# Expert stage's edges and two orders in the mixers: a 16-column router, spare blocks on one token tile, a first tile normalised early

**Profiler page.** The page is one execution under the profiler, slowest core; times in us unless marked ns, Lnnn a source line. Parts: engine busy times, 40 slices in busy tenths (PEclk is TensorE's granted clock), DMA queues, the critical chain, the costliest instruction groups (busy, mean ns, idle before and its releaser), DMA issues.

```text
span 2336.8 us, 36851 instructions
## 1 busy us (share of the span) xinstructions
PE 2225.9 (95%) x14733; PEld 1947.8 (83%) x14733; DVE 1622.6 (69%) x2025; ACT 1352.6 (58%) x1855; POOL 61.4 (3%) x55
## 2 busy tenths in 40 slices
PE   7999989999999979999999998999999999998999
PEld 7978878889978968888888887888888889887887
DVE  4758677747658668888888887885577546465773
ACT  4526646535435647777777776566566355465652
POOL 0000040000000120000000000000000000000000
PEclk9999999999999979999999999999999999999999
DMA  8414357655424368999999998434366544343664
GB/s 248 145 56 137 114 171 197 183 187 155 124 88 129 120 205 281 335 327 327 325 333 324 339 336 286 154 127 150 104 176 183 197 153 136 130 147 102 191 188 144
DMA packets 439015, 452.90 MB, mean 194 GB/s; under 512 B 22688, under 2 KB 399776, under 8 KB 438736
## 3 DMA queue, kind: packets, MB, share of 16 engines
q1 hardware_dynamic: 436576, 443.30, 59.9%
q0 software_dynamic: 2288, 7.48, 1.0%
HBM read 449.67 MB, written 1.05 MB: 193 GB/s over the span
## 4 chain that ended last, share of the span: by engine, by line
PE 83%; DVE 9%; ACT 5%; issue 2%; DMA 0%; POOL 0%; SPq 0%; DVEq 0%; ACTq 0%
PE bank L969 12%; PE bank L1471 10%; PE bank L1343 9%; PE bank L1495 7%; PE bank L805 5%; PE bank L1346 5%; PE bank L1474 5%; PE bank L1137 4%; PE bank L808 3%; DVE WL L2405 2%; PE bank L1141 2%; PE bank L915 2%; ACT WH L1755 2%; PE bank L897 1%; PE bank L867 1%
## 5 line engine op out<-in xcount | busy, mean ns | idle before, releaser
L2405 DVE TENSOR_TENSOR WL<-RAW,WH 128x2048 fp32r<-128x2048 f32 (+1 forms) x311 | 707.0, 2275 | 346.5 <-ACT WH L1755 343.7
L1755 ACT ACTIVATE WH<-RAW 128x2048 fp32r<-128x2048 f32 (+1 forms) x311 | 587.9, 1891 | 166.9 <-PE bank L969 119.7
L1343 PE MATMUL bank<-XTB,WH 128*128 128x512 f32 x960 | 240.4, 392 | 0.0
L1343 PEld LDWEIGHTS bank<-XTB,WH 128*128 128x128 f32 x960 | 172.7, 189 | 30.9
L1471 PE MATMUL bank<-WH,XTB 128*128 128x512 f32 (+1 forms) x712 | 165.6, 376 | 0.5 <-DVE XTB L2968 0.5
L1137 PE MATMUL bank<-XTB,WH 128*128 128x256 f32 x1024 | 145.2, 292 | 1.9 <-ACT WH L1755 1.9
L1471 PEld LDWEIGHTS bank<-WH,XTB 128*128 128x128 f32 x712 | 122.8, 189 | 21.8 <-DVE XTB L2968 0.9
L1137 PEld LDWEIGHTS bank<-XTB,WH 128*128 128x128 f32 x1024 | 131.4, 195 | 9.2 <-issue 3.8
L1346 PEld LDWEIGHTS bank<-XTB,WL 128*128 128x128 f32 x960 | 131.0, 190 | 9.4
L1346 PE MATMUL bank<-XTB,WL 128*128 128x256 f32 x960 | 133.9, 282 | 0.0
L2405 DVE TENSOR_TENSOR XWL<-XRAW,WH 128x2048 fp32r<-128x2048 f32 (+1 forms) x53 | 116.9, 2209 | 22.5 <-ACT WH L1755 21.6
(11 more groups left out here) (508 smaller groups left out, 4213.1 us busy)
## 6 DMA issues: line engine op xcount, KB each, us to landing
RAW<-in_exp_w SPq DMA_DIRECT2D x204, 512.0 KB, 5.9
XRAW<-in_exp_w SPq DMA_DIRECT2D x148, 512.0 KB, 5.9
RAW<-in_w_in SPq DMA_DIRECT2D x106, 512.0 KB, 4.7
RAW<-in_ffn_w_gu SPq DMA_DIRECT2D x88, 512.0 KB, 4.9
RAW<-in_ffn_w SPq DMA_DIRECT2D x66, 512.0 KB, 4.4
RAW<-in_ffn_w_down SPq DMA_DIRECT2D x44, 512.0 KB, 4.0
RAW<-in_xa_w_kv SPq DMA_DIRECT2D x32, 512.0 KB, 4.5
RAW<-in_od_w_in SPq DMA_DIRECT2D x24, 512.0 KB, 4.1
```

Of the source, the lines that this page charges most:

```text
L1343: mm(dst[:, :], wh[:, k, e * P:(e + 1) * P], XTB[:, :, k, :], start=(k == 0), stop=False)
L1755: av(whi(u), raw(u), ACT.Copy).then_inc(sem("wh_ready"), 1)
L2405: v.tensor_tensor(wlo(u), raw(u), whi(u).bitcast(fp32), ALU.subtract).then_inc(sem("wl_ready"), 1)
```

**Timings so far.**

| what | value |
|---|---|
| device time, median of 3 | 2338.49 us (2337.41 to 2338.78) |
| the profiled execution, its span | 2338.56 us, 2336.8 us |
| PE busy | 2225.9 us (95%) |
| VectorE, ScalarE, GpSimd busy | 1622.6 us (69%), 1352.6 us (58%), 61.4 us (3%) |
| chain that ended last, by engine | PE 83%, DVE 9%, ACT 5%, issue 2% |
| 849.6 to 879.1 us (norm, router, selection): PE busy, granted clock | 21.46 of 29.50 us, 0.60 |
| 879.1 to 1449.6 us (the 11 blocks): PE busy | 566.79 of 570.50 us |
| 1454.1 to 1484.0 us (norms, start of ev): PE busy, granted clock | 20.55 of 29.90 us, 0.80 |

**Task.**

```python
# mixer: gated sum over four branches, then the output product
merged = sum(sigmoid(gate[b]) * (branch_out[b] @ w_branch[b]) for b in range(4))
x = layernorm(ALPHA * x + merged @ w_out)
# mixture of experts: 8 experts of width 1408, two per token, softmax over the two logits
logits = x @ router_w + router_b
val, idx = top_k(logits, 2);  w = softmax(val)
y = sum(w[j] * ((silu(x @ w1[idx[j]]) * (x @ w3[idx[j]])) @ w2[idx[j]]) for j in range(2))
x = layernorm(ALPHA * x + y)
# second block, even layer
h = rmsnorm(x, norm_mix[0]);  proj = h @ ev_w_in; ...
```

**Patch.**

- Router: the high and low halves of the router weight lie side by side as 16 stationary columns, and the token tile (high and low parts, 256 columns) moves past them: 8 matmuls for a tile in place of 24. The result is turned back, and its parts are added, by two small products for each tile.
- The count of tokens over 128 no longer comes ahead of the first selection. The weight splits of the first two units come after the router on ScalarE.
- Spare blocks gather from and scatter to the second token tile only.
- So the first token tile is complete after block 7. Its two norms are made beside block 8, its transposes beside the last block, and the next stage's first products on it stand ahead of the last scatter.
- Ring places in the expert stage are counted back from its end.
- Mixers: VectorE in place of GpSimd makes the last branch's addition for the first two of four pairs; the last gates of the recurrence come after the indexer's Relu on ScalarE.

```diff
-RAW_AT = [ring_place(u, RING, RING + 3) for u in range(len(PLACES))]
+    return (u - end + spare + end % ring) % wide if U0["moe"] <= u < end else u % ring
+RAW_AT = [ring_place(u, RING, RING + 3, 5) for u in range(len(PLACES))]
...
# PE, router
-                        for n, (x, w) in enumerate(((XTH, RWH), (XTH, RWL), (XTL, RWH))):
-                            for k in range(KT):
...
-                                last = mm(bank[0][:, t * NEXP:(t + 1) * NEXP], x[:, k, tt], w[:, k, :], ...)
+                        for k in range(KT):
+                            low_part("moe", t, k)
+                            last = mm(half(0)[0:2 * NEXP, t, :], RWS[:, k, :], XTB[:, :, k, t * P:(t + 1) * P], ...)
+                        last.then_inc(sem("router_psum"), 1)
+                    for t in range(NT):
+                        pe.wait_ge(sem("router_out"), t + 1)
+                        for x, pick in enumerate((PICK[0:2 * NEXP, :], ident[0:2 * NEXP, 0:NEXP])):
+                            last = mm(bank[6][:, t * NEXP:(t + 1) * NEXP], ESIL[0:2 * NEXP, t, x * P:(x + 1) * P], pick, ...)
...
# PE, spare blocks
+                def tiles_of(b):
+                    return range(NT) if b < NEXP else range(1, NT)
...
-                        for t in range(NT):          # gathered(b), slots(b), scattered(b)
+                        for t in tiles_of(b):
...
-                    pe.wait_ge(sem("y_low"), b + 1)
+                    pe.wait_ge(sem("y_high"), b + 1)
...
+                            if x is YL and t == tiles_of(b)[0]:
+                                pe.wait_ge(sem("y_low"), b + 1)
...
# PE, the seam to the next stage
+                        if i == 2 and b == NBLK - 1:
+                            transposed("ev", XM, 0)
-                scattered(NBLK - 1)
-                transposed("ev", XN, 0)
+                return final                         # final() is scattered(NBLK - 1)
-                first_tok("ev", u0, "ev", XN)
+                first_tok("ev", u0, "ev", XN, between=final)
...
                     high(g, 0)
+                    if g == 0 and between is not None:
+                        between()
...
# ACT
-                    gates(f"s{c}")
+                    if c < 3:
+                        gates(f"s{c}")
...
+                gates(f"s{NCH - 1}")
...
+                for t in range(NT):
+                    root("moe", t)
+                    xt_out("moe", t)
+                    tokens_high(t)
+                    act.wait_ge(sem("router_psum"), t + 1)
+                    av(ESIL[0:2 * NEXP, t, :], half(0)[0:2 * NEXP, t, :], ACT.Copy).then_inc(sem("router_out"), 1)
+                for i in range(2):
+                    split_high(u0 + i)
...
+                        if n == 12 and b == NEXP:
+                            av(TINY[:, 78:79], col("eps_rms"), ACT.Sqrt)
+                            root("ln_moe", 0)
+                        if n == 15 and b == NEXP:
+                            root("ev", 0)
...
+                        if n == 14 and b == NBLK - 1:
+                            xt_out("ev", 0, "norm_mix0")
# DVE, mixers
-                                    v.tensor_tensor(MTMP[:, j % 4, :, :], g, half(MERGE_BANKS[j % 4]), ALU.mult)\
-                                        .then_inc(sem("merge_taken"), 1)
+                                    signal(v.tensor_tensor(MTMP[:, j % 4, :, :], g, half(MERGE_BANKS[j % 4]), ALU.mult), "merge_taken")
+                                    if br == 3 and fp < 2:
+                                        dve.wait_ge(sem("merge_added"), 10 * L + fp + 3)
+                                        v.tensor_tensor(acc, MTMP[:, j % 4, :, :], acc, ALU.add).then_inc(sem("merged"), 1)
...
# DVE, the norms of the expert stage's end, in four parts
+            def moe_norm(t):
...
+                        if b == NEXP and n in (11, 12, 14, 16):
+                            next(tile0)
+                        if n == 15 and b == NBLK - 1:
+                            xt_low("ev", 0, "norm_mix0")
...
-            layer_norm(3, "moe", "ln_moe", U0["ev"])
+            for part, _ in enumerate(moe_norm(1)):
+                if part == 2:
+                    low(U0["ev"] + 1)
+            xt_low("ev", 1, "norm_mix0")
```

More of the change, by code:

```diff
@@ L173, with ring_place @@
 LOADS = {"kmix": len(KMIX_COLS), "tokw": len(TOK_COLS)}
-def ring_place(u, ring, wide):
-    first = U0["moe"]
-    return (u - first) % wide if first <= u < STAGE_END["moe"] else u % ring
-RAW_AT = [ring_place(u, RING, RING + 3) for u in range(len(PLACES))]
-HIGH_AT = [ring_place(u, HALF, HALF + 1) for u in range(len(PLACES))]
+def ring_place(u, ring, wide, spare):
+    end = STAGE_END["moe"]
+    return (u - end + spare + end % ring) % wide if U0["moe"] <= u < end else u % ring
+RAW_AT = [ring_place(u, RING, RING + 3, 5) for u in range(len(PLACES))]
+HIGH_AT = [ring_place(u, HALF, HALF + 1, 3) for u in range(len(PLACES))]
 def loaded_value(u):
@@ L725, in _ @@
                 rows("mix", L, 0)
-                for k in range(12):
+                for k in (0, 1, 2, 3, 4, 5, 6, 7, 10, 11):
                     fp = (k % 2 + 2 * (k // 4)) if k < 8 else k - 8
@@ L729, in _ @@
                     if k > 1:
-                        pool.wait_ge(sem("merge_added"), 8 * L + min(k - 1, 8))
+                        pool.wait_ge(sem("merge_added"), 10 * L + min(k - 1, 8))
                     acc = MRG[:, 2 * fp:2 * fp + 2, :]
                     nc.gpsimd.tensor_tensor(acc, MTMP[:, k % 4, :, :], acc, ALU.add)\
-                        .then_inc(sem("merged" if k >= 8 else "merge_added"), 1)
+                        .then_inc(sem("merge_added"), 1)
                 pool.wait_ge(sem("normed"), 4 * L + 2)
@@ L817, in feat, with first_tok @@
                 last.then_inc(sem("gemm_done"), 1)
-            def first_tok(stage, u, norm, src, free=None):
+            def first_tok(stage, u, norm, src, free=None, between=None):
                 def high(g, t):
@@ L1383, in router @@
                             transposed("moe", X, 1)
-                        tt = slice(t * P, (t + 1) * P)
-                        for n, (x, w) in enumerate(((XTH, RWH), (XTH, RWL), (XTL, RWH))):
-                            for k in range(KT):
[L1387 to L1392, removed]
+                        for k in range(KT):
+                            low_part("moe", t, k)
+                            last = mm(half(0)[0:2 * NEXP, t, :], RWS[:, k, :], XTB[:, :, k, t * P:(t + 1) * P], start=(k == 0),
+                                      stop=(k == KT - 1))
+                        last.then_inc(sem("router_psum"), 1)
+                    for t in range(NT):
+                        pe.wait_ge(sem("router_out"), t + 1)
+                        for x, pick in enumerate((PICK[0:2 * NEXP, :], ident[0:2 * NEXP, 0:NEXP])):
+                            last = mm(bank[6][:, t * NEXP:(t + 1) * NEXP], ESIL[0:2 * NEXP, t, x * P:(x + 1) * P], pick, start=(x == 0),
+                                      stop=(x == 1))
                     last.then_inc(sem("router_psum"), 1)
@@ L1399, in ranks @@
                         for q in range(t + 1):
-                            mm(bank[1][:, t * NEXP:(t + 1) * NEXP], prefix[:, q, t * P:(t + 1) * P], ROUTED[:, q, :],
-                               start=(q == 0), stop=(q == t))
+                            last = mm(bank[1][:, t * NEXP:(t + 1) * NEXP], prefix[:, q, t * P:(t + 1) * P], ROUTED[:, q, :],
+                                      start=(q == 0), stop=(q == t))
+                    last.then_inc(sem("router_psum"), 1)
                     for q in range(NT):
-                        last = mm(bank[1][:, NT * NEXP:(NT + 1) * NEXP], ones, ROUTED[:, q, :], start=(q == 0), stop=(q == 1))
+                        last = mm(bank[0][:, 0:NEXP], ones, ROUTED[:, q, :], start=(q == 0), stop=(q == 1))
                     last.then_inc(sem("router_psum"), 1)
+                def tiles_of(b):
+                    return range(NT) if b < NEXP else range(1, NT)
                 def gathered(b):
@@ L1411, in gathered @@
                     for h in range(2):
-                        for t in range(NT):
+                        for t in tiles_of(b):
                             for x in (XKH, XKL):
                                 last = mm(bank[6 + h][:, :], SELS[:, b % 2, t, :], x[:, t, h * 512:(h + 1) * 512],
-                                          start=(t == 0 and x is XKH), stop=(t == 1 and x is XKL))
+                                          start=(t == tiles_of(b)[0] and x is XKH), stop=(t == 1 and x is XKL))
                         last.then_inc(sem("prep_psum"), 1)
@@ L1429, in slots @@
                     pe.wait_ge(sem("routing"), 2 + (b >= NEXP))
-                    for t in range(NT):
+                    for t in tiles_of(b):
                         sel = SELS[:, b % 2, t, :].bitcast(fp32)
                         nc.tensor.transpose(bank[6][:, t * P:(t + 1) * P], sel, ident)
```

(71 more changed lines are left out.)

42 lines of the change are left out of this document (20 added, 22 removed).

**After the run.** The edit saved 1.2% of the run time.

The kernel after takes 2311.56 us (median of 4 runs, 2310.83 to 2312.53) against 2338.64 us: 27.1 us less, a ratio of 0.9883 with an interval of 0.9871 to 0.9895. Its profiled execution took 2312.53 us, with a span of 2310.8 us, 26.0 us under the span before.

The account below looks back on a forecast made before the run. PE was taken to bound the expert stage's blocks, and a serial chain of VectorE, ScalarE and short PE pieces its edges. Terms of 5, 5, 12 and 11 us sum to 33, less 1: 2306 us, range 2297 to 2318.

Parts of the forecast that it names:

- End of the stage: End of the expert stage: only the second tile's norm remains after the last products, its transposes come near 1462; 12 us saved.
- Start of the stage: Start of the expert stage: earlier second tile, fewer router matmuls, count off the selection's path, less the turn back; 5 us saved.
- Spare blocks: Three spare blocks of the expert stage: eight 512-column matmuls fall away in each, if the loads keep up; 5 us saved.
- 1 us set aside: Anywhere in the kernel: 1 us taken off the summed gain for work that comes back as a wait elsewhere.
- Mixers: Both mixers: shorter PE waits for the merged sums and for the Relu; 11 us saved together.
- VectorE's additions: Merge in each mixer: VectorE adds without GpSimd's 2.28 us an addition and reaches its next multiplications sooner; 3.5 us each.
- the Relu's order: PE's wait for the Relu in each mixer: the new order on ScalarE saves 2 us in each.
- The forecast's way to a slower kernel: Expert stage: loads, new ring places and norms beside block 8 together would give 2345 us; slower had chance 0.02.

**Why the prediction was right, and where its terms were wrong.**

The forecast was 2306 us (2297 to 2318), 32 us less than before; measured were 27.1 us less, 2311.56 us. Direction and range were right. The spare blocks and, in the traces, the mixers brought some 10 us less than forecast, and the two edges of the stage and stages without a forecast some 4 us more, so that the number came out closer than its terms.

The main cause in the traces is the seam between the expert stage and the next one. With the first tile's norms, transposes and first products put back behind the last scatter, and all else as changed, the kernel took 2319.27 us (ratio 0.9921, 0.9904 to 0.9937, against 0.9883, 0.9871 to 0.9895). The time from the copy of the last block's result to the second tile's transposes went from 24.4 to 11.2 us, and was 22.4 us in that kernel, which keeps the shorter last scatter. So the early norms save 11.2 us there, and they take 4.95 us back in the blocks. The two orders in the mixers are the other large part, and they may be as large or larger: with both put back the kernel took 2321.93 us (ratio 0.9933, 0.9916 to 0.9950), though the traces show 5.8 us for them. The runs don't rank the two.

- End of the stage, forecast 12 us: 13.2 us, of which the shorter last scatter is 2. The reading was right: two serial chains of norms, 7.4 us for the first tile and 9.8 us for the second, stood one behind the other after the last products. PE was idle for 5.7 us of the first and made the first tile's products beside the second, at a lower clock (0.80 granted from 1454 to 1484 us). The first of the two chains is now made beside the blocks.
- Start of the stage, forecast 5 us: 6.3 us in the profiled execution, about 5.2 us by the four other kernels with the new router, where the clock fell earlier (34.29 less some 29.1 us). The split of a weight unit, which stood ahead of the first tile's high part on ScalarE, was worth 3.2 us when moved alone on the kernel before (2334.26 against 2338.87 us, ratio 0.9985, 0.9975 to 0.9996; the first up product 31.06 us behind the first tile's addition in place of 34.29); the forecast had 2.5 us for it. Old router and old count, put back, cost 2.1 us in the trace, and 2313.16 us in time, which doesn't differ clearly from the kernel after; the forecast had 2.5 us for both after the turn back.
- Spare blocks, forecast 5 us net of everything, with 1 us set aside anywhere for work that returns as a wait. This step failed. The smaller gathers and scatters saved 4.35 us, somewhat less than the 5.4 us that the pace of 0.91 us for four products gives for 24 products. But the early norms cost 4.95 us in the blocks, so these took 571.4 us against 570.8. Norms that are off the path still stand in the order of two engines that prepare every weight unit: ScalarE waited 3.31 us for VectorE's result with the next unit's split behind it. With the root moved behind that split the interval fell from 54.12 to 51.88 us; without early norms it was 50.14. What makes up the last 1.7 us was not separated: PE's second wait of 1.43 us is in it, and two table loads on ScalarE, one ahead of the norms and one behind them, may have a part.
- Those table loads take 1.28 us each here, and the next activation starts within 0.02 us of their end. The Trainium skill (ScalarE: Activation LUTs, What ACT_TABLE_LOAD costs) gives the same 1.28 us and adds a drain to about 2.66 us in all; that drain isn't to be seen in this trace, and the measurement decides.
- Mixers, forecast 11 us (7 for VectorE's additions, 4 for the Relu's order): 5.3 us between the traces before and after, 5.8 us in the profiled execution with both orders put back, but 10.4 us between the medians. So the sum is not shown to be wrong; its parts are. The additions were sized too high: the wait for the merged sums fell only from 4.8 to 3.6 us in a mixer, and the stretch around the merge became 2.4 us shorter in the second mixer and 0.3 to 1.5 us in the first, in place of 3.5 each. The first two pairs were ready earlier, but the other two are still added by GpSimd, 2.3 us each, and their multiplications still stand behind the first pairs' low parts on VectorE. The Relu's order was sized too low: the wait fell from 2.7 to 1.3 us, and with it went a fall of the clock (0.96 and 0.91 granted in the 40 us around the two waits, 1.00 now), so that the stretches around the two waits became 2.1 and 3.4 us shorter in place of 2 each. Falls of the clock at other places of the mixers took some of it back in the profiled execution.
- The last 1.8 us of the traces' difference lie in stages that the change does not touch, and were not forecast. Most of it stands where the clock differed on the same code: 0.91 granted from 1605 to 1625 us before and 1.00 from 1581 to 1601 us after, 0.83 from 1920 to 1940 us before and 0.91 from 1896 to 1916 us after. Whether the change has a part in that was not tested.

The forecast's way to a slower kernel had three parts: a stage held by its loads, a first unit held back by the new ring places, and norms beside block 8 that stall PE. The third came about, at 4.95 us. The first did not: the blocks ran with loads at 333 GB/s and took 566.4 us once the early norms were out of them. Of the second nothing shows in the start of the stage, which became shorter.

**What to carry to other kernels.**

A tile that is complete before its stage ends can have its norms made beside the rest: that gave 11.2 us at the seam here, for 4.95 us in the blocks. But place each step in the streams of the engines that also feed PE so that nothing waits in them: an early step that waits 3.3 us for another engine stops the weight splits behind it. When an engine is off the path on average, read what its next instruction is for at the edges: one weight split moved behind the critical copies gave 3.2 us. If a helper engine's serial additions set the end of a chain, moving half of them shortens it by less than half (4.8 to 3.6 us of wait here). And price a wait of PE by the clock behind it too: one that became 1.4 us shorter gave 2.1 and 3.4 us.

**What the runs showed of the hardware.**

The granted clock fell behind a wait of 2.7 us and not behind one of 1.3 us at the same place: around the Relu's two waits it was 0.96 (150 to 190 us) and 0.91 (660 to 700 us) in the four kernels with the longer wait, and 1.00 in the four with the shorter one. It also fell, for the same code, in one execution and not in the next: 0.79 from 224 to 232 us in the kernel after and 1.00 in the one with the first tile's norms put back behind the last scatter, PE busy for all 8 us in both, with 50 and 66 products. That fall to the lower of the two levels (1.2 and 2.4 GHz) for part of the window cost 1.5 us, at the one place where it was isolated. The Trainium skill (TensorE: Matmul & The Clock Gate, Part 1: The HAM clock gate) calls the number of slow products at a kernel's start variable from run to run; here a whole fall in the middle of the kernel came or stayed away. That makes a term of 1 to 3 us in a single trace a loose one: in these kernels the stretch from the first tile's addition to the first up product was 28.9 to 29.1 us four times and 27.99 us once.
